# Modulations as row products on VectorE in the feed-forward layers, instead of matmuls between the mixers' tiles

**Trace summary.** How to read it: one execution, slowest core, us unless ns; L and a number is a source line. 1 busy time by engine, 2 the same in 40 slices (tenths; PEclk the granted TensorE clock), 3 DMA queues, 4 the chain that set the end, 5 groups by cost and what they waited for, 6 DMA issues and landing times.

```text
span 2294.1 us, 39767 instructions
## 1 busy us (share of the span) xinstructions
PE 2213.0 (96%) x17214; PEld 2007.9 (88%) x17214; DVE 1293.3 (56%) x1955; ACT 1106.0 (48%) x1743; POOL 54.6 (2%) x100
## 2 busy tenths in 40 slices
PE   7999989999999999999999999999999989999998
PEld 7998779998999899879998876988888886779997
DVE  4556755547545766465557447654444664576665
ACT  5444555445444554355446637453333453465554
POOL 0000010000000001110000000000000000000000
PEclk9999999999999999999999999999999999999999
DMA  7545556554454545566442211122222433304441
GB/s 287 191 182 192 206 202 240 183 184 182 169 200 168 204 191 198 201 229 235 177 177 106 92 74 38 38 74 94 111 115 104 160 119 126 111 19 178 175 182 54
DMA packets 52639, 353.63 MB, mean 154 GB/s; under 512 B 8176, under 2 KB 8560, under 8 KB 10224
## 3 DMA queue, kind: packets, MB, share of 16 engines
q1 hardware_dynamic: 48672, 347.10, 40.4%
q10 hardware_dynamic: 720, 3.58, 0.4%
q0 software_dynamic: 3072, 0.40, 0.1%
HBM read 349.61 MB, written 1.05 MB: 153 GB/s over the span
## 4 chain that ended last, share of the span: by engine, by line
PE 89%; DVE 6%; ACT 3%; issue 1%; DMA 1%; SPq 0%; ACTq 0%; DVEq 0%
PE ps L815 14%; PE ps L816 14%; PE ps L817 14%; PE ps L2637 5%; PE ps L2639 5%; PE ps L2638 5%; PE ps L428 3%; PE ps L429 2%; PE ps L430 2%; PE ps L989 2%; PE ps L1604 2%; PE ps L1047 1%; PE ps L2387 1%; PE ps L2389 1%; PE ps L2388 1%; PE ps L1062 1%
## 5 line engine op out<-in xcount | busy, mean ns | idle before, releaser
L388 DVE TENSOR_TENSOR wl<-ring,wh 128x1024 fp32r<-128x1024 f32 x404 | 475.8, 1222 | 279.4 <-ACT wh L383 279.2
L815 PE MATMUL ps<-xs,wh 128*128 128x256 f32 x1760 | 503.3, 286 | 26.0 <-DVE wl L402 9.7
L816 PE MATMUL ps<-xs,wl 128*128 128x256 f32 x1760 | 501.6, 285 | 0.0
L817 PE MATMUL ps<-xs,wh 128*128 128x256 f32 x1760 | 501.5, 285 | 0.0
L383 ACT ACTIVATE wh<-ring 128x1024 fp32r<-128x1024 f32 x404 | 403.5, 1050 | 183.2 <-PE ps L817 130.3
L815 PEld LDWEIGHTS ps<-xs,wh 128*128 128x128 f32 x1760 | 341.7, 194 | 29.0 <-issue 12.6
L816 PEld LDWEIGHTS ps<-xs,wl 128*128 128x128 f32 x1760 | 341.8, 194 | 0.0
L817 PEld LDWEIGHTS ps<-xs,wh 128*128 128x128 f32 x1760 | 341.6, 194 | 0.0
L815 PE MATMUL ps<-hh,wh 128*128 128x256 f32 x880 | 249.1, 283 | 0.7 <-DVE hl L950 0.7
L816 PE MATMUL ps<-hh,wl 128*128 128x256 f32 x880 | 249.0, 283 | 0.0
L817 PE MATMUL ps<-hl,wh 128*128 128x256 f32 x880 | 249.0, 283 | 0.0
(11 more groups left out here) (470 smaller groups left out, 4138.7 us busy)
## 6 DMA issues: line engine op xcount, KB each, us to landing
ring<-wstream SPq DMA_DIRECT2D x328, 1024.0 KB, 4.9
ada_rows<-ada_stage POOLq DMA_DIRECT2D x96, 4.0 KB, 4.3
CN<-consts ACTq DMA_DIRECT2D x1, 1136.0 KB, 5.2
X<-xin SPq DMA_DIRECT2D x4, 256.0 KB, 5.4
ring<-wstream SPq DMA_DIRECT2D x2, 512.0 KB, 7.0
X<-cin ACTq DMA_DIRECT2D x1, 1024.0 KB, 8.7
out<-X SPq DMA_DIRECT2D x4, 256.0 KB, 2.5
PT__65<-pin ACTq DMA_DIRECT2D x1, 512.0 KB, 6.0
```

Of the source, the lines that this page charges most:

```text
L388: dve.tensor_tensor(lo, tile_of(i), hi.bitcast(F32), ALU.subtract).then_inc(low_part, 1)
L815: pe.matmul(out, wh[:, w, c, :], x_hi, start=start, stop=False, skip_group_check=True)
L816: pe.matmul(out, wl[:, w, c, :], x_hi, start=False, stop=False, skip_group_check=True)
L817: return pe.matmul(out, wh[:, w, c, :], x_lo, start=False, stop=True, skip_group_check=True)
```

**Old kernel.**

| | before |
|---|---|
| median of 3 runs | 2293.03 us (2290.6 to 2293.27) |
| the profiled execution | 2295.41 us, span 2294.1 us |
| TensorE busy | 2213.0 us, 96% |
| VectorE busy | 1293.3 us, 56% |
| ScalarE busy | 1106.0 us, 48% |
| DMA | 353.63 MB, mean 154 GB/s |
| the chain that ended last | TensorE 89%, VectorE 6%, ScalarE 3% |

**Task.**

```python
def _adaln(cond, w, b):                      # w: 1024 x 6144
    return jnp.split(jax.nn.silu(cond) @ w + b, N_MOD, axis=-1)

for i in range(DEPTH):                       # second block, DEPTH = 2
    sh1, sc1, g1, sh2, sc2, g2 = _adaln(c, w_ada, b_ada)
    csh1, csc1, cg1, csh2, csc2, cg2 = _adaln(c_ctx, w_ada, b_ada)
    h = x * (1.0 + sc1) + sh1
    hc = xc * (1.0 + csc1) + csh1
    ...                                      # mixer, layer norm, conv feed-forward
```

**Change tried.** The 48 matmul slots become 32 slots of row products. A slot holds two blocks of the transposed weight (128 outputs by 1024 inputs). VectorE multiplies a block by the silu of the condition, which lies as one row of 1024 on every partition, and sums along the row in the same instruction. The first 64 blocks are taken for both conditions, two products for each block, one block in each of 16 iterations of the first four feed-forward layers. The last 32 blocks, for the sample's condition alone, ride in the feed-forward of both streams in the second block. There, the slots of the first half of the down weights now hold half as much each, and the rest of them and one more slot per pair carry these blocks. The copies, the moves into rows and the transposing matmuls go, and `fill` in the layer norms `ffn1_0`, `ab`, `ffn1_1` and `c` is nine matmuls on constants.

```diff
-SECTIONS = ([("ffn1_0", 33), ("ada", 1), ("ab_in", 1), ("ada", 3)] + [("ab_in", 1), ("ada", 1)] * 4
...
+SECTIONS = ([("ffn1_0", 33), ("ab_in", 7), ("alibi", 2), ("ab_out", 4), ("ffn2_0", 33), ("ple_p_0", 1), ("ple_g_0", 4), ("ffn1_1", 33),
...
+             ("ple_g_1", 4), ("l0_in", 9), ("rpb", 2), ("l0_out", 4), ("l0_ffn", 56),
...
+ADA_PAIRS = range(2, 10)
...
                 LOADS.append(ROW[name] + j)
                 FREED.append(("wl", TILE0[key] + 6 * (j // 3) + (2, 5, 6)[j % 3]))
+                if ffn < 4 and j % 3 == 2 and j // 3 in ADA_PAIRS:
+                    LOADS.append(ROW["ada"] + len(ADA_AT))
+                    ADA_AT.append(len(LOADS) - 1)
+                    FREED.append(("ada", len(ADA_AT)))
...
-        def pe_ada(n):
...
-        def act_ada(mms):
...
-        def pool_ada():
...
-        def pe_adaln():
...
+        def act_cond(j):
+            act.dma_start(cond[j][:, :], crow[:, j, :]).then_inc(in_cond[j], 16)
+
+        def act_cond_silu(j, load):
+            act.wait_ge(in_cond[j], 16 * load)
+            act.activation(cond[j][:, :], cond[j][:, :], ACT.Silu).then_inc(cond_ready[j], 1)
+
+        def dve_ada(a, u, layer, block, j):
+
+            w = slot(ADA_AT[a])[:, u * D:(u + 1) * D]
+            return dve.scalar_tensor_tensor(w if layer and block >= 16 or j else ada_out[:, :], w, 1.0, cond[j][:, :], ALU.mult, ALU.mult,
+                                            accum_out=MOD[:, layer, block, j:j + 1])
+
+        def dve_ada_both(f, n):
+
+            a = len(ADA_PAIRS) * f + n // 2
...
+            if n % 2 == 0:
+                dve.wait_ge(*loaded(ADA_AT[a]))
+            layer, block = divmod(2 * a + n % 2, 48)
+            for j in range(2):
+                done = dve_ada(a, n % 2, layer, block, j)
+            if n % 2:
+                done.then_inc(ada_done, 1)
...
+        def pe_busy(n, b):
+
+            for _ in range(n):
+                pe.matmul(row(b), ident, CN[:, CCOL["cosA"]:CCOL["cosA"] + T], start=True, stop=True, skip_group_check=True)
...
                 hidden(t)
                 if t + 1 < NT:
                     dve_low(i0 + 3 * t + 5)
+                if f < 4 and (t + 1) // 2 in ADA_PAIRS:
+                    dve_ada_both(f, t + 1 - 2 * ADA_PAIRS.start)
...
             for t in range(3, 12):
                 pe_tile(t0 + t, bank(t))
-                if t % 2 and t < 10:
-                    pe_ada(8)
...
             tile(6)
             tile(7)
-            pe_ada(8)
             tile(8)
             tile(9)
-            pe_ada(8)
...
+                if m == 7:
+                    dve_plus_bias(1, slice(16, 48), slice(0, 1), (4,))
+                    dve.wait_ge(mod_ready, 4)
+                    dve_ln_columns(((2, "l1_ln1g", "l1_ln1b", 1, 3),), slice(0, 1))
...
-            fill = (lambda: pe_ada(12),) * 2
+            fill = (lambda: pe_busy(9, 6), None)
```

More of the change, by code:

```diff
@@ L33 @@
     ("ple_p_1", 1), ("ple_g_1", 4),
-    ("ada_0", 24), ("ada_1", 24), ("l0_in", 9), ("rpb", 2), ("l0_out", 4),
-    ("l0_ffn", 2 * NPAIR + 12), ("l1_in", 5), ("l1_uq", 6), ("l1_ukv", 2), ("l1_out", 4), ("l1_ffn", 3 * NPAIR),
+    ("ada", 32), ("l0_in", 9), ("rpb", 2), ("l0_out", 4),
+    ("l0_ffn", 4 * NPAIR + 6), ("l1_in", 5), ("l1_uq", 6), ("l1_ukv", 2), ("l1_out", 4), ("l1_ffn", 3 * NPAIR),
 ]
@@ L47 @@
     + [("sink", HEADS), ("b_cw", 16), ("b_cb", 4), ("b_ba", 4), ("b_bx", 4), ("b_lam", 4)]
-    + [("c_cw", 96), ("c_alog", 8), ("c_dt", 8), ("c_ng", 1), ("cond", 16), ("ada_b0", 48), ("ada_b1", 48)]
+    + [("c_cw", 96), ("c_alog", 8), ("c_dt", 8), ("c_ng", 1), ("ada_b0", 48), ("ada_b1", 48)]
     + [("q_gain", 1), ("k_gain", 1), ("cq_gain", 6), ("ckv_gain", 2)]
@@ L61 @@
           ("cosA", T), ("sinA", T), ("cosM", T), ("sinM", T),
-          ("after", 128), ("upto", 128), ("upto64", 64), ("minus16", 64), ("in32", 64), ("in64", 64), ("ident64", 64),
-          ("sum4", 32)]
+          ("after", 128), ("upto", 128), ("upto64", 64), ("minus16", 64), ("in32", 64), ("in64", 64), ("ident64", 64)]
 CCOL = {}
@@ L74 @@
 RING = 5
-SECTIONS = ([("ffn1_0", 33), ("ada", 1), ("ab_in", 1), ("ada", 3)] + [("ab_in", 1), ("ada", 1)] * 4
[L76 to L83, removed]
+SECTIONS = ([("ffn1_0", 33), ("ab_in", 7), ("alibi", 2), ("ab_out", 4), ("ffn2_0", 33), ("ple_p_0", 1), ("ple_g_0", 4), ("ffn1_1", 33),
+             ("c_k", 1), ("c_g", 1), ("c_k", 3), ("c_v", 4), ("c_q", 4), ("c_z", 4), ("c_out", 4), ("ffn2_1", 33), ("ple_p_1", 1),
+             ("ple_g_1", 4), ("l0_in", 9), ("rpb", 2), ("l0_out", 4), ("l0_ffn", 56),
+             ("l1_in", 5), ("l1_uq", 6), ("l1_ukv", 2), ("l1_out", 4), ("l1_ffn", 33)])
+ADA_PAIRS = range(2, 10)
 FFNS = ["ffn1_0", "ffn2_0", "ffn1_1", "ffn2_1", "l0", "l1"]
@@ L104 @@
 PREV = []
[L107 to L111, removed]
 def _plan():
@@ L117, in _plan @@
         n0 = len(LOADS)
-        if name == "ada":
-            _ada_slots(count)
-            continue
         if name == "l0_ffn":
@@ L126, in _plan @@
             for k in range(NPAIR):
-                slots = [load, load + 1]
-                LOADS.extend(ROW[name] + 2 * k + j for j in range(2))
+                slots, down = [load, load + 1], load + 2
+                LOADS.extend(ROW[name] + r for r in (2 * k, 2 * k + 1, 2 * NPAIR + k, 3 * NPAIR + k))
                 FREED.extend(("wl", t0 + 5 * k + 3 + j) for j in range(2))
[L130 to L135, removed]
+                ADA_AT.extend((down, load + 3))
+                FREED.extend(("ada", len(ADA_AT) - 1 + j) for j in range(2))
+                load += 4
                 for half in range(2):
@@ L140, in _plan @@
                 proj += 1
-                TILES.append((down, True, k % 2))
+                TILES.append((down, True, 0))
                 TAKEN.append(("pj", proj))
@@ L145, in _plan @@
                     if k % 2 == 0:
-                        LOADS.append(ROW[name] + 2 * NPAIR + 6 + k // 2)
+                        LOADS.append(ROW[name] + 4 * NPAIR + k // 2)
                         FREED.append(("wl", t0 + (5 + j) * NPAIR + min(k + 1, NPAIR - 1) + 1))
@@ L245, in end, with build_program @@
         return self.sem, len(self.names)
-def build_program(nc, wstream, params, consts, xin, cin, pin, wab, out):
+def build_program(nc, wstream, params, consts, xin, cin, pin, wab, crow, out):
     with ExitStack() as top:
@@ L291, in build_program @@
         hT, sg, cg = (put(n, [4, T], over=("hsc", 4096 * i)) for i, n in enumerate(("hT", "sg", "cg")))
[L292 to L295, removed]
+        cond = [put("cond_x", [D]), put("cond_ctx", [D], over=("hsc", 8192))]
+        e_tmp = put("e_tmp", [T])
         att_small = put("att_small", [3, 16])
@@ L298, in build_program @@
         ln_sum, ln_sq = put("ln_sum", [4, T], over=("hsc", 0)), put("ln_sq", [KC, T], over=("hsc", 4096))
-        ln_col = put("ln_col", [3, 2, KC, 2], over=("cond", 0))
-        ln_res = put("ln_res", [3, 2, KC], over=("cond", 512))
+        ln_col = put("ln_col", [3, 2, KC, 2])
+        ln_res = put("ln_res", [3, 2, KC])
         free = put("free", [3296])
+        ada_out = put("ada_out", [D], over=("free", 0))
         ps = top.enter_context(nc.psum_tensor("ps", [P, 8, 512], F32))
@@ L318, in build_program @@
         slot_loaded = [sem(f"slot_loaded{i}") for i in range(RING)]
-        rows_written = [sem(f"rows_written{i}") for i in range(4)]
         high_part, low_part = sem("high_part_done"), sem("low_part_done")
@@ L322, in build_program @@
         gate_up_done, down_done = sem("gate_up_done"), sem("down_done")
-        ada_done, ada_copied = sem("ada_slot_done"), sem("ada_copied")
+        ada_done, in_cond = sem("ada_slot_done"), [sem("in_cond_x"), sem("in_cond_ctx")]
         x_high, x_low = sem("x_high_done"), sem("x_low_done")
@@ L336, in build_program @@
         ple_proj, ple_gate, x_ple, ple_bias = (sem(n) for n in ("ple_proj", "ple_gate", "x_ple", "ple_bias"))
-        mod_ready, mod_rows = sem("mod_ready"), sem("mod_transposed")
-        cond_ready = sem("cond_ready")
+        mod_ready = sem("mod_ready")
+        cond_ready = [sem("cond_x_ready"), sem("cond_ctx_ready")]
         scored, maxed, exped, normed = (sem("att_" + n) for n in ("scored", "maxed", "exped", "normed"))
@@ L453, in tile_done @@
             return signal[name], value
-        ada = {"mm": 0, "copied": 0}
-        def pe_ada(n):
[L460 to L476, removed]
@@ L497, in pe_adaln @@
-        def pe_adaln():
[L498 to L505, removed]
-        def dve_adaln():
[L508 to L518, removed]
+        def act_cond(j):
+            act.dma_start(cond[j][:, :], crow[:, j, :]).then_inc(in_cond[j], 16)
@@ new lines, in dve_ada_both @@
+        def dve_ada_both(f, n):
+            a = len(ADA_PAIRS) * f + n // 2
+            if n == 0:
+                if f == 0:
+                    dve.wait_ge(cond_ready[0], 1)
+                dve.wait_ge(cond_ready[1], (1, 2, 2, 3)[f])
+            if n % 2 == 0:
```

(129 more changed lines are left out.)

37 lines of the change are left out of this document (removed).

**Effect.** The kernel now needs 1.6% less time.

| | before | after |
|---|---|---|
| median | 2292.82 us (2290.6 to 2293.27, 4 runs) | 2255.86 us (2251.05 to 2257.64, 4 runs) |
| ratio | | 0.9839, 95% interval 0.9827 to 0.9852 |
| the profiled execution | 2295.41 us, span 2294.1 us | 2256.25 us, span 2254.9 us |
| TensorE busy | 2213.0 us | 2175.1 us |
| VectorE busy | 1293.3 us | 1469.4 us |

A forecast was written before the change was run, and what follows sets the result against it. TensorE was taken to set the end, nearly always busy in the mixers. Gains of 22 + 7 + 3 less 1 given back made 31 us, so 2262 us was predicted, with a range of 2250 to 2279.

The forecast's parts named there:

- The rival: In the mixers: the gain comes from ring slots, ScalarE copies, GpSimd-queue moves and their waits; at least half would stay, below 2275 us.
- TensorE bounds the mixers: TensorE sets the end: busy for 237.3 of 240 us in mixer c and 101.0 of 111 in mixer ab.
- 22 of 27.4 us in mixer c: Mixer c: modulation products hold TensorE 27.4 us; 22 counted as gain, since some hid waits for VectorE and ScalarE.
- 7 of 9.6 us in mixer ab: Mixer ab: modulation products hold TensorE 9.6 us; 7 counted as gain, with 10 us already idle there.
- The feed-forward layers stay as long as they are: Four feed-forward layers: two added products cost 2.4 us per iteration, VectorE holds 6.8 of 8.64 us, no lengthening.
- 3 us for the gates and the transposing matmuls: Gate between the layers, 1.5 us of products, and the transposing products after them: 3 us of gain together.
- 1 us given back in the feed-forward of both streams: Feed-forward of both streams: new small VectorE steps there lose about 1 us of the gain.
- The way to the other side: Feed-forward layers: products take 2.4 us, VectorE 9.2 us per iteration, 64 lose about 38 us, ending near 2300; slower 0.08.
- the sum of 31: Whole kernel: forecast gain in us, 22 for mixer c, 7 for mixer ab, 3 for gate and transposing products, less 1.

**Why the prediction came out right, and where it was off.**

The main cause of the 37 us is TensorE's own time in the modulation matmuls of the two mixers. With those matmuls alone put back on constants, and none of their loads, copies, moves and waits, the kernel took 2284.56 us, 0.9977 of the kernel before beside it (2290.55 us), where the change alone has 0.9839: 31.6 us of the gain went. With half of them left out in the kernel before, and all the rest kept, it gained 12.7 us. The rival, that the bookkeeping around them was the cost, keeps 5.3 us (2.3 to 8.0), and about 3 us where executions with the same granted clock are compared.

- **TensorE bounds the mixers.** It was said that its busy time of 237.3 us in 240 us of mixer c makes each removed matmul count. Right: mixer c fell from 250.4 to 229.65 us.
- **22 of 27.4 us in mixer c.** 20.8 us were measured, right in size, so 6.6 us of the busy time did not come back. The reason that was given, that some products hid waits, holds for 2.9 of them. The 24 matmuls ahead of the output, 2.95 us long, had stood in a wait, and without them TensorE idled 4.43 us there instead of 1.56. In the kernel before:

```profile
977.87 2.95 PE L472 MATMUL ps<-ring,cond 128*32 128x256 f32 x48
982.38 0.36 PE L428 MATMUL ps<-xs,wh 128*128 128x256 f32 x1 [1.56 <-DVE xs L2157]
```

  Another 2.4 us are the work of TensorE's clock, which the prediction did not reckon with. While it was at work, TensorE had the lower of its two clocks, 0.50 of full, for 10.2 us of mixer c before and for 17.1 us after (with the matmuls put back, 6.8). Length, busy time, granted clock, DMA share and GB/s of these stretches, before and then after:

```profile
777.50:784.50 7.00, 7.00 (x42) 0.51 0.53 176
818.60:822.10 3.50, 3.50 (x61) 0.51 0.94 393
```

```profile
763.90:770.70 6.80, 6.80 (x34) 0.50 0.46 167
798.00:804.90 6.90, 6.90 (x81) 0.51 0.01 2
951.63:955.04 3.41, 3.19 (x16) 0.50 0.00 0
```

  The same matmuls, with no block among them, took 12.05 us from 797.21 us on after the change, 10.5 us in the kernel before and with the matmuls put back, and 8.97 us in the kernel with half of them left out, where no lower clock fell on them. So the longer stretch at 798 us took 1.6 us of the gain, and the one behind the wait 0.8. Each of these figures is from one trace, and why the clock fell at 764 and 798 us is open. Without these 2.4 us the 22 blocks between the tiles would have given 23.2 us, 1.05 each, where a block of eight matmuls in the timeline moved the next matmul back by 1.09.
- **7 of 9.6 us in mixer ab.** This is the term that was mis-sized: 11 us were measured, more than all of the 9.6. It was argued that this mixer, with 10 us of idle time in it, would hide part. Some of it was hidden: put back alone, the nine blocks of eight matmuls cost 8.6 us, the first two of them 0 and 0.4 and the other seven 1.18 each. Most of the idle time lies elsewhere, in the attention and the gates of the recurrence, and those seven stood in stretches of dense tiles. From the norm to the gates of the recurrence the mixer gained 6.3 us for five blocks (46.5 to 40.2 us), from the attention's end to the next norm 4.7 us for four (37.8 to 33.1), and between them nothing. So 8.6 us was the worth of the matmuls where 7 was reckoned, and two pieces of the other 2.3 us can be seen, which the sum did not have at all. Three copies of modulation results on ScalarE (0.91 us, at 217.88 us) stood ahead of the mixer's first split, which so started 0.8 us later after the norm than in the changed kernel and in the one with the matmuls put back. And right behind, in the stretch of the first five blocks, the kernel before had the lower clock for 3.4 us, and fell back by another 1.5 us:

```profile
228.10:231.60 3.50, 3.50 (x19) 0.51 1.01 379
```

  Neither the changed kernel nor the one with the matmuls put back has that. Busy share over a whole mixer does not say what is idle next to the matmul that goes.
- **The feed-forward layers stay as long as they are.** Right. A product of 128x1024 took 1.22 us where 1.17 was estimated from the splits, the iteration stayed at 8.64 us, and with the products cut to 16 columns the kernel took 2256.04 us against 2255.86, with 200.1 us from norm to norm in ffn2_0 and ffn2_1 either way. The Trainium skill, "Vector Engine (DVE) Microarchitecture Reference", "Points that are easy to get wrong", says that this form of instruction with two SBUF sources that are not bf16 halves its throughput. The measurement decides here: 1219 to 1222 ns with the row sum, against 1222 ns of a plain float32 subtraction of the same shape.
- **What was not foreseen** is 0.8 us in each of ffn2_0 and ffn2_1. Three copies of modulation results stood ahead of the next splits on ScalarE. In the kernel before, the start of ffn2_0:

```profile
338.39 0.91 ACT L486 ACTIVATE ada_stage<-ps 128x256 f32<-128x256 f32 x3
...
339.19 2.96 ACT L383 ACTIVATE wh<-ring 128x1024 fp32r<-128x1024 f32 x3
340.28 3.50 DVE L388 TENSOR_TENSOR wl<-ring,wh 128x1024 fp32r<-128x1024 f32 x3 [0.76 <-ACT wh L383]
...
342.70 0.38 PE L815 MATMUL ps<-xs,wh 128*128 128x256 f32 x1 [0.79 <-DVE wl L388]
```

  TensorE waited 0.79 us for the split; after the change that wait is gone, and the layer is 0.8 us shorter, with the matmuls put back too. This part of the gain belongs to the bookkeeping.
- **3 us for the gates and the transposing matmuls, 1 us given back in the feed-forward of both streams.** From the second gate to the norm of mixer l0 the time fell by 2.2 us, the first gate with its feed-forward layer by 1.2, near the 3 in sum. But of the 2.2 us only 0.7 lie where the transposing matmuls stood; 1.3 are in a stretch at 1355 to 1370 us of the kernel before, where the clock was at its lower level for 3.4 us and after the change was not, so this term came out by luck. The feed-forward of both streams gave nothing back (371.1 to 370.7 us).
- **The way to the other side.** The prediction said that twice the product time would cost about 38 us, since VectorE would hold 9.2 us of work in an iteration of 8.64. The products did not take twice as long. With each of them done twice, the kernel took 2324.99 us, 70 us more than without, not 38: its iterations took 9.85 us. The estimate summed VectorE's instructions and left out that it also waits for ScalarE in each iteration, 0.48 and 0.52 us. The danger was nearly twice as large as it was priced.

The two profiled spans are 39 us apart, 8 more than the sum of 31. Mixer ab gives 4 of the 8, the copies ahead of the two feed-forward layers 1.6, the feed-forward of both streams 1.4, and a stretch of unchanged code at 1940 to 1960 us of the kernel before another 1.4: it had 6.8 us at the lower clock before and 3.4 after the change (19.97 and 18.54 us). Mixer c takes 1.2 away, and smaller differences make up the rest. The lower clock so shifts single stages by 1 to 2.5 us, in both directions; over the whole execution the mean granted clock was nearly the same, 0.990 and 0.991.

What is left open: what decides where the clock falls, other than a long idle gap just before; and the few microseconds that the bookkeeping keeps are shown as a sum, of which 2.4 are traced to copies on ScalarE that stood ahead of splits.

**What to carry to other kernels.**

Where one engine is busy without a gap, small work on it that another engine can do as well, here thin matmuls with 32 stationary columns, is worth moving even at a bad rate: about 32 us of TensorE's time were bought with 194 us of VectorE's, at no cost that shows, since that time was idle in a loop that another engine paces. Before a gain of one or two microseconds in a stage is put down to the change, compare TensorE's granted clock in that stage in both traces. Read the gain at each place from the distance between the neighbours in the timeline, not from the busy share of the stage. Before more is loaded on the helper, add its waits for other engines inside the loop to its work: at 6.5 us of VectorE's work in 8.64 us the loop held, at about 8.85 us plus 1 us of waits it set the pace.

**What the runs showed of the hardware.**

A VectorE product of two float32 rows of 1024 with a row sum takes 1.22 us, as a plain subtraction does, and the read of the accumulator, 0.08 us, runs under the next instruction (starts 1.14 us apart).

After an idle gap of 4.43 us, TensorE's granted clock was 0.61 of full over the next 4.4 us: for 3.4 us of them it was at 0.50, the lower of its two levels, and matmuls of 256 columns started 0.21 us apart instead of 0.12. After a gap of 1.56 us in the kernel before, and with the gap filled with constants, it stayed at 1.00. Gaps in between went either way: ahead of ffn1_1, TensorE idled 3.32 us both in the kernel before and with the matmuls put back, and the clock over the 9 us with this gap in it was 0.67 in the one (563 to 572 us) and 1.00 in the other (559 to 568). The Trainium skill, "TensorE: Matmul & The Clock Gate", Part 1, gives the two levels as 1.2 and 2.4 GHz and makes the clock depend on how busy the engine has been; the traces agree. The loss behind the gap of 4.43 us was about 0.8 us, so matmuls on constants in a gap of this size bring little by themselves.

The lower clock costs what it says where TensorE is busy without a gap: the same matmuls took 8.97, 10.5 and 12.05 us with 0, 3.4 and 6.9 us of lower clock in them.
